# Norm weights spread by eight DMAs from SBUF to SBUF instead of six matmuls with six ACT copies, in an 8-core decoder-layer kernel

## Chip, cores and metric

The kernel runs on 8 cores of one Trainium2 chip, in float32 throughout. Each core runs the same program on its own 32 of the 256 sequence rows and reads all the weights itself; the cores exchange nothing. The metric is the device time in microseconds (us) of the slowest core. Before the change it is 858.47 us (median of 3 runs, 858.27 to 858.68).

## What is computed

One layer of a decoder trunk (DEPTH = 1, D = 2048, 256 rows, 256 memory rows). The reference, cut to its frame:

```
h = rmsnorm(x, g[0])
aq, ak, av, fz, iv, qz, gz = split(h @ w_in)            # seven blocks of 1024 columns
attn = dilated_attention(aq, ak, av, rel_bias)          # 8 heads, three dilated windows, relative bias
hg = hgrn2(fz, iv, qz, gz, lb, hg_norm)                 # gated recurrence, normed per head, times hg_norm, times silu(gz)
x = x + rmsnorm(concat([attn, hg]) @ w_out, g[1])
hc = rmsnorm(x, g[2]);  mn = rmsnorm(mem, g[3])
x = x + rmsnorm(cross_attention(hc @ w_cq, mn @ w_ckv) @ w_co, g[4])
hf = rmsnorm(x, g[5])
gate, up = split(hf @ w_gate_up)
x = x + rmsnorm((silu(gate) * up) @ w_down, g[6])
```

`rmsnorm(x, g)` is `x / sqrt(mean(x*x) + eps) * g`. The change is about five of the norm weights, g[1], g[2], g[4], g[5] and g[6], and about `hg_norm`.

## The kernel before

**Layout.** A core holds its 32 rows of 2048 as a tile of 128 partitions by 512: partition 32*j + r is row r, columns 512*j to 512*j + 511 (`TILES` = 4, `OWN` = 32, `NB` = 512). A norm weight must therefore stand in SBUF as [128, 512] with the same 512 numbers on all 32 partitions of a quarter j. `gains` is such a tile for five weights, [128, 5, 512]; `hg_gain` is [128, 256] for `hg_norm`. In DRAM they lie as `gain_rows`, 4 rows (one per quarter) of 2816 numbers, which one DMA of 44 KB (L760) brings to `gain_in` on partitions 0 to 3. `gain_in` is part of the scratch tile `early`, which `log_forget(0)` writes over (L788).

**The stream of weights.** SyncE (SP) issues all big loads in one written order, as granules of 1 MB (128 partitions by 8 KB; 0.75 MB for `w_gu_last`) into a ring of 11 slots. Ahead of a granule SP waits until its slot is free (`granule_used`) and until an earlier granule has landed (L309), so that 3 to 5 are on the way. The order is: x, then w_q and w_f mixed, w_k, w_gz and w_hv in two groups, w_av, w_out, w_cq, w_ck, w_cv, w_co, w_gu, w_down.

**TensorE (PE).** After x is normed and turned, a loop over 8 heads multiplies two or three w_q granules (L362) and then that head's w_f granule (L450), which gives the forget gates. In the rounds h = 0 to 5 one more matmul follows (L461): a [4, 128] selection matrix `sel` times `gain_in`, which puts one weight on all 128 partitions of the PSUM bank `low`. Each such matmul waits for ACT's copy of the one before. After round 7 come the recurrence's scores (`decay_scores`, which also use `low`), the attention, and from w_out on one product after another as granules land.

**ScalarE (ACT).** It issues its own small DMAs on a second DMA queue. In the head loop it takes exp of each gate (L805), in rounds 0 to 5 copies the spread weight out of `low` (L809), after rounds 1 and 2 issues four DMAs each that lay the relative bias out by diagonals from SBUF to SBUF (L816: 32 KB each, 32 rows of 1 KB read from one partition of `beta`), and after round 5 copies q and calls `log_forget(0)` (L821, L788). Nothing before the head mixing needs `hg_gain`, and nothing before the end of w_out needs `gains`.

These lines hold the part that the change replaces, on PE and on ACT:

```
if h == 0:
    pe.wait_ge(gain_landed, DMA); pe.wait_ge(sel_landed, DMA); pe.wait_ge(own_ready, 1)
else:
    pe.wait_ge(gain_copied, h)
nc.tensor.matmul(low[:, 0:GAIN_W[h]], sel[:, :], gain_in[:, h * NB:h * NB + GAIN_W[h]], ...)
...
act.wait_ge(gain_spread, h + 1)
nc.scalar.activation(to, low[:, 0:GAIN_W[h]], ACT.Copy).then_inc(gain_copied, 1)
```

Of the kernel before, what the change touches and what calls it, by code (L numbers as in the profile page):

```python
# [23 lines left out]
ACT = mybir.ActivationFunctionType  # L24
# [3 lines left out]
P = 128  # L28
D = 2048
SEQ = 256  # L30
OWN = SEQ // CORES
PAST = SEQ - OWN
TILES = P // OWN
KT = SEQ // P
DC = D // P
NB = D // TILES
# [4 lines left out]
DH = 128  # L41
HEAD_GROUPS = HEADS // TILES
# [14 lines left out]
DMA = 16  # L57
# [23 lines left out]


GAIN_OUT, GAIN_CQ, GAIN_CO, GAIN_FF, GAIN_Y, GAIN_HG = range(6)
GAIN_W = (NB,) * 5 + (HEAD_GROUPS * DH,)
NORMS = ("x", "o0", "o1", "y0", "r0", "mem", "y1", "r1", "y2")
SQUARES = ("x0", "x1", "o0", "o1", "y0", "r0", "mem0", "mem1", "y1", "r1", "y2")
SUMS = ("y0", "r0", "y1", "r1", "y2")
# [22 lines left out]
def trunk(nc, d, beta_dram, out):  # L110
    ctx = ExitStack()
    with ctx:
        def sb(name, shape, dt=F32):
            return ctx.enter_context(nc.sbuf_tensor(name, shape, dt))

        def sem(name):
            return ctx.enter_context(nc.semaphore(name))
# [7 lines left out]
        early = sb("early", [P, 8704])  # L125
        gains = sb("gains", [P, 5, NB])
        hg_gain = sb("hg_gain", [P, HEAD_GROUPS * DH])
        consts = sb("consts", [P, 3 * P + (LEVELS + 1) * OWN])
        sel = sb("sel", [TILES, P])
        onehot = sb("onehot", [REL_BUCKETS + 1, DISTANCES])  # L130
        rel = sb("rel", [REL_BUCKETS + 1, HEADS])
        beta = sb("beta_sb", [HEADS, DISTANCES])
# [27 lines left out]
        gate = b_own  # L160
        junk = q_rows
        g_row_x = early[0:1, 0:D]
        gain_in = early[0:TILES, 2048:2048 + sum(GAIN_W)]
        g_row_mem = early[0:1, 0:D]
        spare = early[:, 2560:2560 + SPARE * GRANULE].rearrange("p (n k) -> p n k", n=SPARE)
        tmp = early[:, 2048:2560]
# [17 lines left out]
        turned, mid, low, big = bank[0:2], bank[2], bank[3], bank[4:8]  # L184
# [7 lines left out]
        mem_landed = [sem(f"mem_landed{t}") for t in range(KT)]  # L192
        mask_rows_landed, rel_landed, gain_landed, g_x_landed, g_mem_landed = (
            sem("mask_rows_landed"), sem("rel_landed"), sem("gain_landed"), sem("g_x_landed"), sem("g_mem_landed"))
        onehot_landed, sel_landed = sem("onehot_landed"), sem("sel_landed")
        bias_rows_landed = [sem(f"bias_rows_landed{h}") for h in range(HEADS)]
        blank, ident_made, flip_made, same_made = sem("blank"), sem("ident_made"), sem("flip_made"), sem("same_made")
        masks_spread, masks_copied, own_turned, own_ready = (
            sem("masks_spread"), sem("masks_copied"), sem("own_turned"), sem("own_ready"))
# [1 line left out]
        ones_set, rel_one_set = sem("ones_set"), sem("rel_one_set")  # L201
        beta_done, beta_copied, bias_turned, bias_ready = (
            sem("beta_done"), sem("beta_copied"), sem("bias_turned"), sem("bias_ready"))
        gain_spread, gain_copied, g_x_spread, g_mem_spread = (
            sem("gain_spread"), sem("gain_copied"), sem("g_x_spread"), sem("g_mem_spread"))
        squared, summed, logged, normed = sem("squared"), sem("summed"), sem("logged"), sem("normed")
        x_gained, mem_rows_ready = sem("x_gained"), sem("mem_rows_ready")
        x_rows_ready = [sem(f"x_rows_ready{t}") for t in range(KT)]
# [113 lines left out]
        def _(pe):  # L322
# [80 lines left out]
            def next_operand(name, done):  # L403
# [8 lines left out]
                             start=True, stop=True).then_inc(masks_spread, 1)  # L412
# [8 lines left out]
            for j in range(TILES):  # L421
                mm = nc.tensor.matmul(tile(low, j), ident[:, P - OWN:P], rows[:, 1, j * NB:(j + 1) * NB],
                                      start=True, stop=True)
# [16 lines left out]
            for h in range(HEADS):  # L440
                for c in range(sum(Q_BY_HEAD[:h]), sum(Q_BY_HEAD[:h + 1])):
                    turn_wait(pe, f"h{c // 2}")
                    project(big[0], h_t[:, c, PAST:SEQ], G_Q[c], c == 0, c == DC - 1)
                w = granule(G_F[h])
                if h >= 2:
                    pe.wait_ge(fz_exp, h - 1)
                for c in range(DC):
                    if h == 0 and c % 2 == 0:
                        turn_wait(pe, f"h{c // 2}")
                    mm = nc.tensor.matmul(big[1 + h % 2][:, 0:SEQ], w[:, c * P:(c + 1) * P], h_t[:, c, :],  # L450
                                          start=c == 0, stop=c == DC - 1)
                mm.then_inc(granule_used, 1)
                if h < len(GAIN_W):

                    if h == 0:
                        pe.wait_ge(gain_landed, DMA)
                        pe.wait_ge(sel_landed, DMA)
                        pe.wait_ge(own_ready, 1)
                    else:
                        pe.wait_ge(gain_copied, h)  # L460
                    nc.tensor.matmul(low[:, 0:GAIN_W[h]], sel[:, :], gain_in[:, h * NB:h * NB + GAIN_W[h]],  # L461
                                     start=True, stop=True).then_inc(gain_spread, 1)
                if h == 6:
                    pe.wait_ge(q_rows_ready, 1)
                    turn("q", [q_rows[:, i * P:(i + 1) * P] for i in range(BC)])

                    for landed in bias_rows_landed:
                        pe.wait_ge(landed, DMA)
                    pe.wait_ge(mask_landed, DMA)
                    pe.wait_ge(beta_copied, 1)  # L470
                    pe.wait_ge(flip_made, 1)
                    nc.tensor.matmul(mid[:, :], flip, bias_rev[:, :, :].rearrange("p g s -> p (g s)"), start=True, stop=False)
                    spread(mid[:, :], key_mask[:, :], start=False).then_inc(bias_turned, 1)
# [52 lines left out]

            pe.wait_ge(gain_copied, len(GAIN_W))
            pe.wait_ge(k_past_ready, 1)  # L530
            pe.wait_ge(q_lev_ready, 1)
            decay_scores(0)
# [42 lines left out]
            for k in range(DC):  # L575
# [3 lines left out]
                g = k // TILES  # L579
# [21 lines left out]
            for c in range(DC):  # L601
                j, i = divmod(c, BC)
# [38 lines left out]
            for c in range(DC):  # L641
                j, i = divmod(c, BC)
# [60 lines left out]
        def _(act):  # L703
# [54 lines left out]
            act.dma_start(rel[0:REL_BUCKETS, :], d["rel_bias"]).then_inc(rel_landed, DMA)  # L758
            act.dma_start(onehot[:, :], d["onehot"]).then_inc(onehot_landed, DMA)
            act.dma_start(gain_in, d["gain_rows"]).then_inc(gain_landed, DMA)  # L760
            act.dma_start(sel[:, :], d["sel"]).then_inc(sel_landed, DMA)
            nc.scalar.preload_act_table_set("natural_log_exp_and_others")

            act.wait_ge(ones_set, 1)
# [19 lines left out]
            def log_forget(a):  # L784

                act.wait_ge(fz_sum, a + 1)
                hs = slice(TILES * a, TILES * (a + 1))
                nc.scalar.activation(logf[:, hs, :], gate_f[:, hs, :], ACT.Ln).then_inc(logf_ready, 1)  # L788
                act.wait_ge(logf_ready, a + 1)
                nc.scalar.activation(gate_f[:, hs, :], logf[:, hs, :], ACT.Exp, scale=-1.0).then_inc(f_ready, 1)  # L790
# [8 lines left out]
                nc.scalar.activation(lev[:, :, ns], lev[:, :, ns], ACT.Exp).then_inc(decay_ready, 1)  # L799


            act.wait_ge(g_x_spread, BC)
            for h in range(HEADS):
                act.wait_ge(granule_used, G_F[h] + 1)
                nc.scalar.activation(gate_f[:, h, :], big[1 + h % 2][:, 0:SEQ], ACT.Exp, scale=-1.0).then_inc(fz_exp, 1)  # L805
                if h < len(GAIN_W):
                    act.wait_ge(gain_spread, h + 1)
                    to = hg_gain[:, :] if h == GAIN_HG else gains[:, h, :]
                    nc.scalar.activation(to, low[:, 0:GAIN_W[h]], ACT.Copy).then_inc(gain_copied, 1)  # L809
                if h in (1, 2):  # L810

                    act.wait_ge(beta_copied, 1)
                    for head in range(TILES * (h - 1), TILES * h):
                        g, j = divmod(head, TILES)
                        row = beta[head:head + 1, 0:SEQ]
                        act.dma_start(bias_rev[OWN * j:OWN * (j + 1), g, :],  # L816
                                      bass.AP(tensor=row.tensor, offset=row.offset,
                                              ap=[list(row.ap[0]), [1, OWN], [1, SEQ]])).then_inc(
                            bias_rows_landed[head], DMA)
                if h == 5:  # L820
                    nc.scalar.activation(q_rows[:, :], big[0][:, :], ACT.Copy).then_inc(q_rows_ready, 1)  # L821

                    log_forget(0)
                if h == 6:
                    decays(0)

                    at, k = TURN_AT["q"]
                    act.wait_ge(turn_done[at], k + 1)
                    nc.scalar.activation(q_t[:, :].rearrange("p (j i t) -> p i j t", j=TILES, i=BC),
                                         turned[at][:, :].rearrange("p (i j t) -> p i j t", i=BC, j=TILES),  # L830
                                         ACT.Copy).then_inc(turn_copied[at], 1)
                    turn_wait(act, "q")
                    nc.scalar.activation(qz_e[:, :], q_t[:, HEADS * OWN:], ACT.Exp, scale=-1.0).then_inc(qz_exp, 1)
                    act.wait_ge(bias_turned, 1)
                    nc.scalar.activation(bias[:, :, :].rearrange("p g s -> p (g s)"), mid[:, :], ACT.Copy).then_inc(bias_ready, 1)
# [106 lines left out]
        def _(dve):  # L942
# [195 lines left out]
            nc.vector.tensor_scalar(gate_e[:, :], gate_e[:, :], 1.0, None, ALU.add).then_inc(gate_step, 1)  # L1138
            dve.wait_ge(gate_step, 1)
            nc.vector.reciprocal(gate_e[:, :], gate_e[:, :]).then_inc(gate_step, 1)  # L1140
            dve.wait_ge(gain_copied, len(GAIN_W))
            nc.vector.tensor_tensor(gate[:, :], gate[:, :], hg_gain[:, :], ALU.mult).then_inc(gate_step, 1)
            dve.wait_ge(gate_step, 3)
            nc.vector.tensor_tensor(gate[:, :], gate[:, :], gate_e[:, :], ALU.mult).then_inc(gate_step, 1)
# [180 lines left out]
```

## Time and profile before

| | |
|---|---|
| median of 3 runs | 858.47 us |
| the profiled execution | 857.78 us |
| its span on the slowest core (core 7) | 856.0 us |
| spans of the 8 cores | 851.8 to 856.0 us |
| DMA bytes | 286.39 MB, mean 335 GB/s |
| PE busy | 602.8 us (70%) |
| DVE, ACT busy | 75.1 us, 66.9 us |

The span runs from the first to the last instruction of the slowest core. Busy shares are of that span. The DMA share counts how much of the time of the core's 16 DMA engines was taken by packets. Queue q1 is SP's, q10 is ACT's, q8 and q14 carry instructions and tables.

### The profile page before, as it was taken

What the parts mean: (1) busy time and instruction counts of PE and PEld (TensorE: products, weight loads), DVE (VectorE), ACT (ScalarE), POOL (GpSimd) and SP (SyncE); (2) the same over time, 40 slices, a digit from 0 to 9 for tenths busy, and PEclk for the clock granted to TensorE, in tenths of its full rate; (3) what the DMA queues carried; (4) which work ended last, traced back from release to release, by engine and by line L of the source; (5) the groups of instructions that cost most, each with busy time, mean ns of one, the idle gap of its engine ahead of it and who ended that gap; (6) DMA issues with size and microseconds to landing.
All of it is one profiled execution on the core that took longest, in us unless ns stands there. A gap on an engine that the chain in (4) does not pass through costs nothing.

```text
span 856.0 us, 8256 instructions; the slowest of 8 cores (851.8 to 856.0 us)
## 1 busy us (share of the span) xinstructions
PE 602.8 (70%) x3595; PEld 211.3 (25%) x3595; DVE 75.1 (9%) x149; ACT 66.9 (8%) x129; POOL 2.8 (0%) x14
## 2 busy tenths in 40 slices
PE   4999988998577855875555665666566576566665
PEld 1666775785011211620011000100000010000000
DVE  2100561220020100100000000000000000000000
ACT  3200330210030000000000000000000000000000
POOL 1000000000000000000000000000000000000000
PEclk9999998999565578885557555555555555555555
DMA  9999999999999999999999999999999999999996
GB/s 287 343 346 347 328 337 325 345 341 340 328 345 345 330 342 346 345 333 339 343 343 338 336 341 346 337 332 337 347 341 341 335 343 341 334 329 339 342 315 229
DMA packets 42100, 286.39 MB, mean 335 GB/s; under 512 B 4742, under 2 KB 6347, under 8 KB 10444
## 3 DMA queue, kind: packets, MB, share of 16 engines
q1 hardware_dynamic: 41378, 285.37, 98.4%
q8 instruction: 28, 0.46, 0.2%
q10 hardware_dynamic: 688, 0.51, 0.2%
q14 instruction: 6, 0.05, 0.0%
HBM read 285.34 MB, written 0.26 MB: 334 GB/s over the span
## 4 chain that ended last, share of the span: by engine, by line
DMA 77%; PE 19%; DVE 1%; issue 1%; ACT 0%; SPq 0%; DVEq 0%; ACTq 0%
DMA ring<-in_w_gu 21%; DMA ring<-in_w_down 16%; DMA ring<-in_w_gu_last 8%; PE bank L450 7%; DMA ring<-in_w_cq 6%; DMA ring<-in_w_ck 6%; DMA ring<-in_w_out 6%; DMA ring<-in_w_co 6%; DMA ring<-in_w_av 4%; DMA ring<-in_w_cv 3%; PE bank L362 2%; PE bank L378 2%; PE bank L391 2%; PE bank L340 1%; PE bank L369 1%
## 5 line engine op out<-in xcount | busy, mean ns | idle before, releaser
L666 PE MATMUL bank<-ring,early 128*32 128x512 f32 (+1 forms) x768 | 162.6, 941 | 98.6 <-DMA ring<-in_w_gu 72.2
L362 PE MATMUL bank<-ring,early 128*32 128x512 f32 x600 | 141.6, 1042 | 78.7 <-DMA ring<-in_w_down 50.0
L666 PEld LDWEIGHTS bank<-ring,early 128*32 128x32 f32 x768 | 19.4, 138 | 238.7 <-DMA ring<-in_w_gu 166.8
L362 PEld LDWEIGHTS bank<-ring,early 128*32 128x32 f32 x600 | 15.5, 140 | 199.4 <-DMA ring<-in_w_down 112.8
L450 PE MATMUL bank<-h_t,ring 128*128 128x256 f32 x256 | 57.4, 382 | 0.0
L450 PEld LDWEIGHTS bank<-h_t,ring 128*128 128x128 f32 x256 | 48.0, 190 | 12.3 <-issue 6.1
L391 PE MATMUL bank<-att_t,rows 128*128 128x128 f32 x320 | 37.4, 277 | 1.0 <-DVE att_t L947 0.6
L391 PEld LDWEIGHTS bank<-att_t,rows 128*128 128x128 f32 x320 | 36.5, 193 | 2.5 <-issue 1.6
L369 PE MATMUL bank<-ring,early 128*32 128x512 f32 x128 | 21.8, 765 | 19.8 <-DMA ring<-in_w_ck 19.0
L362 PE MATMUL bank<-ring,mix_t 128*32 128x512 f32 x104 | 22.1, 945 | 12.7 <-DMA ring<-in_w_out 12.7
L369 PE MATMUL bank<-ring,wide_t 128*32 128x512 f32 x128 | 20.6, 769 | 8.6 <-DMA ring<-in_w_cv 8.6
L932 ACT ACTIVATE early<-bank 128x512 f32<-128x512 f32 (+1 forms) x3 | 1.7, 562 | 299.4 <-PE bank L666 299.4
L378 PE MATMUL bank<-h_t,wide_t 128*128 128x256 f32 x96 | 25.0, 414 | 0.0
L1198 DVE TENSOR_TENSOR early<-bank,early 128x512 f32<-128x512 f32 (+1 forms) x3 | 1.9, 647 | 253.2 <-ACT early L932 253.2
L378 PEld LDWEIGHTS bank<-h_t,wide_t 128*128 128x128 f32 x96 | 19.3, 209 | 7.2 <-issue 4.6
L981 DVE TENSOR_TENSOR early<-bank,gains 128x512 f32<-128x512 f32 x3 | 2.1, 691 | 203.9 <-ACT q_rows L742 203.9
L340 PE MATMUL bank<-consts,rows 128*128 128x128 f32 x64 | 13.3, 370 | 3.6 <-DVE rows L1010 3.1
L356 PE MATMUL bank<-early,ones 1*128 1x512 f32 x16 | 15.3, 1096 | 0.0
L362 PE MATMUL bank<-ring,h_t 128*32 128x512 f32 x128 | 15.0, 597 | 0.0
L742 ACT ACTIVATE q_rows<-bank 128x512 f32<-128x512 f32 (+1 forms) x5 | 2.3, 468 | 154.0 <-PE bank L362 78.8
L340 PEld LDWEIGHTS bank<-consts,rows 128*128 128x128 f32 x64 | 10.4, 194 | 9.6 <-DVE rows L1010 4.8
L340 PE MATMUL bank<-consts,wide 128*128 128x128 f32 x48 | 10.1, 366 | 2.8 <-DVE att_t L947 2.3
(145 smaller groups left out, 281.7 us busy)
## 6 DMA issues: line engine op xcount, KB each, us to landing
ring<-in_w_gu SPq DMA_DIRECT2D x64, 1024.0 KB, 12.3
ring<-in_w_down SPq DMA_DIRECT2D x43, 1024.0 KB, 12.1
ring<-in_w_gu_last SPq DMA_DIRECT2D x32, 768.0 KB, 11.6
ring<-in_w_q SPq DMA_DIRECT2D x16, 1024.0 KB, 12.9
ring<-in_w_cq SPq DMA_DIRECT2D x16, 1024.0 KB, 12.5
ring<-in_w_ck SPq DMA_DIRECT2D x16, 1024.0 KB, 12.6
ring<-in_w_cv SPq DMA_DIRECT2D x16, 1024.0 KB, 12.0
ring<-in_w_co SPq DMA_DIRECT2D x16, 1024.0 KB, 12.4
```

Source lines behind the costliest of these rows:

```text
L340: mm = nc.tensor.transpose(turned[at][:, n * P:(n + 1) * P], source, ident)
L356: return nc.tensor.matmul(to, ones[0:1, 0:P], rhs, start=start, stop=stop)
L362: mm = nc.tensor.matmul(tile(to, j), operand, w[:, j * NB:(j + 1) * NB], start=first, stop=last)
L369: mm = nc.tensor.matmul(tile(to, j), operand[:, OWN * j:OWN * (j + 1)], w[:, j * NB:(j + 1) * NB], start=first, stop=last)
L378: mm = nc.tensor.matmul(to[:, 0:SEQ], wide_t[:, c, :], h_t[:, c, :], start=c == 0, stop=c == DC - 1)
L391: mm = nc.tensor.matmul(big[n][:, i * P:(i + 1) * P], rows[:, t, c * P:(c + 1) * P], att_t[:, g % 2, t * P:(t + 1) * P], start=t == 0, sto ...
L450: mm = nc.tensor.matmul(big[1 + h % 2][:, 0:SEQ], w[:, c * P:(c + 1) * P], h_t[:, c, :], start=c == 0, stop=c == DC - 1)
L666: mm = nc.tensor.matmul(tile(to[half], k, width), op_t[:, i, OWN * j:OWN * (j + 1)], w[:, k * width:(k + 1) * width], start=c == 0, stop=c ...
L742: nc.scalar.activation(scratch, source, ACT.Square, accum_out=to_col).then_inc(squared, 1)
L932: nc.scalar.activation(gs[:, 0:width], big[2 * (s % 2)][:, 0:width], ACT.Silu).then_inc(silu_ready, 1)
L981: nc.vector.tensor_tensor(tmp, y, gains[:, k, :], ALU.mult).then_inc(post_scaled, 1)
L1198: nc.vector.tensor_tensor(hid[:, 0:width], big[2 * (s % 2) + 1][:, 0:width], gs[:, 0:width], ALU.mult).then_inc(hid_ready, 1)
```

## The change

PE's six selection matmuls, ACT's six copies, the matrix `sel`, its load and the waits between them are gone. In their place ACT, once it has copied `res` out of `low` and `gain_in` has landed, issues for each quarter j two DMAs from SBUF to SBUF: one reads the 2560 numbers of row j (one partition) 32 times over and writes them to 32 partitions of `gains`, the other does the same with the 256 numbers for `hg_gain`. ACT waits for all eight before `log_forget(0)`, and DVE before it uses `hg_gain`.

```diff
-                if h < len(GAIN_W):
-
-                    if h == 0:
-                        pe.wait_ge(gain_landed, DMA)
-                        pe.wait_ge(sel_landed, DMA)
-                        pe.wait_ge(own_ready, 1)
-                    else:
-                        pe.wait_ge(gain_copied, h)
-                    nc.tensor.matmul(low[:, 0:GAIN_W[h]], sel[:, :], gain_in[:, h * NB:h * NB + GAIN_W[h]],
-                                     start=True, stop=True).then_inc(gain_spread, 1)
...
-            pe.wait_ge(gain_copied, len(GAIN_W))
+            pe.wait_ge(own_ready, 1)
...
-            act.dma_start(sel[:, :], d["sel"]).then_inc(sel_landed, DMA)
...
+            act.wait_ge(gain_landed, DMA)
+            for j in range(TILES):
+                of, to = gain_in[j:j + 1, :], slice(OWN * j, OWN * (j + 1))
+                act.dma_start(gains[to, :, :].rearrange("p g n -> p (g n)"),
+                              bass.AP(tensor=of.tensor, offset=of.offset,
+                                      ap=[list(of.ap[0]), [0, OWN], [1, 5 * NB]])).then_inc(gains_spread, DMA)
+                act.dma_start(hg_gain[to, :],
+                              bass.AP(tensor=of.tensor, offset=of.offset + 5 * NB,
+                                      ap=[list(of.ap[0]), [0, OWN], [1, HEAD_GROUPS * DH]])).then_inc(gains_spread, DMA)
+
             act.wait_ge(g_x_spread, BC)
             for h in range(HEADS):
...
-                if h < len(GAIN_W):
-                    act.wait_ge(gain_spread, h + 1)
-                    to = hg_gain[:, :] if h == GAIN_HG else gains[:, h, :]
-                    nc.scalar.activation(to, low[:, 0:GAIN_W[h]], ACT.Copy).then_inc(gain_copied, 1)
...
+                    act.wait_ge(gains_spread, 2 * TILES * DMA)
                     log_forget(0)
...
-            dve.wait_ge(gain_copied, len(GAIN_W))
+            dve.wait_ge(gains_spread, 2 * TILES * DMA)
```

ACT's own order around the start of the head loop, before the change (`early<-bank` is the exp of a gate, `wide_t<-beta_sb` the bias DMAs):

```order
L782 ACTIVATE res<-bank 128x512 [waits own_turned]
L805 ACTIVATE early<-bank 128x256 [waits granule_used,g_x_spread]
L809 ACTIVATE gains<-bank 128x512 [waits gain_spread]
L805 ACTIVATE early<-bank 128x256 [waits granule_used]
L809 ACTIVATE gains<-bank 128x512 [waits gain_spread]
L816 DMA wide_t<-beta_sb 32x1x256 [waits beta_copied]
```

and with it:

```order
L769 ACTIVATE res<-bank 128x512 [waits own_turned]
L792 DMA gains<-early 32x1x2560 [waits gain_landed]
L795 DMA hg_gain<-early 32x1x256
L792 DMA gains<-early 32x1x2560
L795 DMA hg_gain<-early 32x1x256
L792 DMA gains<-early 32x1x2560
L795 DMA hg_gain<-early 32x1x256
L792 DMA gains<-early 32x1x2560
L795 DMA hg_gain<-early 32x1x256
L802 ACTIVATE early<-bank 128x256 [waits granule_used,g_x_spread]
L802 ACTIVATE early<-bank 128x256 [waits granule_used]
L809 DMA wide_t<-beta_sb 32x1x256 [waits beta_copied]
```

Eight DMAs now stand ahead of the first exp and ahead of the bias DMAs on the same queue. At `log_forget(0)` ACT's row of the change is

```order
L775 ACTIVATE early<-early 128x1024 [waits fz_sum,gains_spread]
```

with a wait on all eight that it didn't have. On PE the head loop before reads

```order
L362 MATMUL bank<-ring,h_t 32x512 x12
L450 MATMUL bank<-h_t,ring 128x256 x16
L461 MATMUL bank<-early,sel 128x512
L362 MATMUL bank<-ring,h_t 32x512 x8
L450 MATMUL bank<-h_t,ring 128x256 x16
L461 MATMUL bank<-early,sel 128x256
L450 MATMUL bank<-h_t,ring 128x256 x16
```

and with the change

```order
L360 MATMUL bank<-ring,h_t 32x512 x12
L448 MATMUL bank<-h_t,ring 128x256 x16
L360 MATMUL bank<-ring,h_t 32x512 x8
L448 MATMUL bank<-h_t,ring 128x256 x32
```

that is, the products of the granules follow one another with nothing between.

## Rows read from the trace of the kernel before

**Rows 1.** Page: the span in 40 slices, DMA share and GB/s; the queues

```profile
DMA  9999999999999999999999999999999999999996
GB/s 287 343 346 347 328 337 325 345 341 340 328 345 345 330 342 346 345 333 339 343 343 338 336 341 346 337 332 337 347 341 341 335 343 341 334 329 339 342 315 229
...
q1 hardware_dynamic: 41378, 285.37, 98.4%
```

**Rows 2.** The chain that ended last, pieces in order: start us, us, what

```profile
59.41 1.05 PE bank L461 x2
...
152.43 1.04 PE bank L369 x8
153.48 20.95 DMA ring<-in_w_av
...
838.62 8.53 DMA ring<-in_w_down
847.20 1.93 PE bank L362 x8
```

**Rows 3.** Lines L461 (PE, with its idle time before) and L809 (ACT): ns min/median/max

```profile
L461 PE MATMUL bank<-early,sel x12: 374/587/692, 37.6 to 91.4; 4*128 4x512 f32 x10, 4*128 4x256 f32 x2
...
  issue: 2.0, 6
...
L809 ACT ACTIVATE gains<-bank x5: 597/597/598, 38.8 to 82.2; 128x512 f32<-128x512 f32 x5
```

**Rows 4.** What SP's queue waited for, 0 to 200 us: us, times, longest

```profile
SPq L311 <- PE bank L484: 4.7, 2, 4.3
SPq L311 <- PE bank L369: 3.3, 4, 1.3
SPq L311 <- PE bank L521: 3.0, 2, 2.6
```

**Rows 5.** Windows: PE, PEld, DVE, ACT, POOL busy, PEclk, DMA share, GB/s

```profile
60.00:80.00 20.00, 20.00 (x112) 12.98 (x111) 0.69 (x1) 1.58 (x3) 0.00 (x0) 1.00 1.00 347
80.00:100.00 20.00, 20.00 (x96) 14.43 (x94) 5.89 (x22) 5.32 (x9) 0.00 (x0) 1.00 1.00 325
...
120.00:140.00 20.00, 17.20 (x285) 15.19 (x284) 8.51 (x23) 3.08 (x5) 0.00 (x0) 0.93 1.00 328
```

**Rows 6.** ACT in order of time, 28 to 93 us: start, us, what, idle before

```profile
29.06 0.57 ACT L782 ACTIVATE res<-bank 128x512 f32<-128x512 f32 x1
37.77 0.38 ACT L805 ACTIVATE early<-bank 128x256 f32<-128x256 f32 x1 [8.14 <-PE bank L450]
...
92.57 1.06 ACT L788 ACTIVATE early<-early 128x1024 f32<-128x1024 f32 x1
```

**Rows 7.** The bias DMAs: ns of one issue, first and last issue, landing

```profile
L816 ACTq DMA_DIRECT2D wide_t<-beta_sb x8: 509/597/609, 49.6 to 62.3; - x8
...
DMA to landing us min/median/max: 6.2/7.3/9.0
```

**Rows 8.** DMA queues at 54 to 57 us: packets, MB, share of 16 engines

```profile
DMA packets 264, 1.10 MB, mean 366 GB/s; under 512 B 54, under 2 KB 141, under 8 KB 141
...
q1 hardware_dynamic: 137, 1.01, 93.0%
q10 hardware_dynamic: 127, 0.09, 9.1%
```

**Rows 9.** The same at 65 to 68 us

```profile
q1 hardware_dynamic: 138, 1.01, 89.9%
q10 hardware_dynamic: 130, 0.09, 9.3%
q14 instruction: 1, 0.01, 0.7%
```

**Rows 10.** The same at 40 to 50 us, with no bias DMA under way

```profile
q1 hardware_dynamic: 462, 3.37, 99.8%
```

More of the change, by code:

```diff
@@ L83 @@
 GAIN_OUT, GAIN_CQ, GAIN_CO, GAIN_FF, GAIN_Y, GAIN_HG = range(6)
-GAIN_W = (NB,) * 5 + (HEAD_GROUPS * DH,)
+GAIN_COLS = 5 * NB + HEAD_GROUPS * DH
 NORMS = ("x", "o0", "o1", "y0", "r0", "mem", "y1", "r1", "y2")
@@ L128, in trunk @@
         consts = sb("consts", [P, 3 * P + (LEVELS + 1) * OWN])
-        sel = sb("sel", [TILES, P])
         onehot = sb("onehot", [REL_BUCKETS + 1, DISTANCES])
@@ L162, in trunk @@
         g_row_x = early[0:1, 0:D]
-        gain_in = early[0:TILES, 2048:2048 + sum(GAIN_W)]
+        gain_in = early[0:TILES, 2048:2048 + GAIN_COLS]
         g_row_mem = early[0:1, 0:D]
@@ L194, in trunk @@
             sem("mask_rows_landed"), sem("rel_landed"), sem("gain_landed"), sem("g_x_landed"), sem("g_mem_landed"))
-        onehot_landed, sel_landed = sem("onehot_landed"), sem("sel_landed")
+        onehot_landed = sem("onehot_landed")
         bias_rows_landed = [sem(f"bias_rows_landed{h}") for h in range(HEADS)]
@@ L203, in trunk @@
             sem("beta_done"), sem("beta_copied"), sem("bias_turned"), sem("bias_ready"))
-        gain_spread, gain_copied, g_x_spread, g_mem_spread = (
-            sem("gain_spread"), sem("gain_copied"), sem("g_x_spread"), sem("g_mem_spread"))
+        gains_spread, g_x_spread, g_mem_spread = sem("gains_spread"), sem("g_x_spread"), sem("g_mem_spread")
         squared, summed, logged, normed = sem("squared"), sem("summed"), sem("logged"), sem("normed")
```

## The prediction

> **What bounds the kernel now.** I read the slices first: the DMA share is 9 (90% or more) in 39 of 40 slices, and the rate stays between 315 and 347 GB/s from the second slice to the last but one [rows 1]. SP's queue alone holds the 16 DMA engines for 98.4% of the span. Then the chain of waits: up to 153.5 us it runs through PE, from there to 847.2 us through the landings of granules, and the last product begins with the last landing [rows 2]. A chain can go through PE early on and still not set the end; what decides is whether PE ever holds the loads back. The queue's own waits say hardly: SP waited for PE some 11 us in all in the first 200 us (4.7, 3.3 and 3.0, [rows 4]), with granules still on the way, and the DMA share in the windows there is 1.00 [rows 5]. So the end is set by when the last byte of 285 MB comes in. PE time saved early is slack; DMA engine time added anywhere is paid at the end.
>
> **What the change takes away.** Six selection matmuls. The view of their line has each as two passes of 0.59 us at the median, the chain shows 1.05 us per full one, and PE idled 0.33 us ahead of each (2.0 us over six) [rows 2, 3]: 5 x 1.05 + 0.7 + 2.0 = 8 us at most, 6 without the idle time. PE reaches round 7 of the head loop some 6 us earlier. That is worth nothing at the end by itself, as PE only gets further into its slack. ACT's six copies (0.6 us each, [rows 3]) and the 2 KB load of `sel` lie beside a busy stream and go at nothing; if their cover were gone they would be 4 us.
>
> **What it adds on ACT.** Eight issues of 0.6 us, by the bias DMAs' issues [rows 7]: 4.8 us. ACT sits idle from 29.6 to 37.8 us, waiting for PE's first w_f product [rows 6], so they end at about 34.5 us and delay nothing. The new wait stands ahead of `log_forget(0)`, reached at 92.6 us before [rows 6] and 6 us sooner now. Behind it are queued the exps of rounds 6 and 7, the turned q and the bias copy, for which PE waits in round 6 and at `decay_scores`. The eight transfers also stand ahead of the bias DMAs on ACT's queue. All of that matters only if the transfers take over 50 us.
>
> **What it adds on the DMA engines.** 4 x 32 x 2560 x 4 B = 1.31 MB for `gains`, 4 x 32 x 256 x 4 B = 0.13 MB for `hg_gain`, 1.44 MB together in 256 packets, 128 of them 10 KB long. No transfer of the trace is like this: 32 long reads of the same bytes in one partition. The nearest are the bias DMAs, SBUF to SBUF, 32 rows of 1 KB out of one partition.
>
> Lower bound: nothing. While they ran, q1 moved 1.01 MB in 3 us, 337 GB/s [rows 8, 9], and without them 3.37 MB in 10 us, 337 GB/s [rows 10]; their bytes came on top (366 GB/s in all).
>
> Middle: the bytes at the stream's own rate, 1.44 MB / 337 GB/s = 4.3 us.
>
> Upper bound: the rate at which one partition is read, with the weights standing behind it. In both stretches q10 moved 0.09 MB in 3 us, 30 GB/s, with four transfers queued [rows 8, 9]. At 30 GB/s, 1.44 MB take 48 us. Does the stream wait meanwhile? The shares of all queues add up to 102.1% and 99.9% [rows 8, 9], 99.8% alone [rows 10]: an engine carries one packet at a time, and the time it takes is the engine's, whichever queue it is from. With 1 KB packets that didn't hurt. A 10 KB packet that shares 30 GB/s with 15 others lasts 10240 B x 16 / 30 GB/s = 5.5 us, and all 16 engines get such packets at once, 8 each. Between them the weights get turns: 1.01 MB is 123 packets of 8 KB against 88 of 1 KB, 1.4 per small one [rows 8]. For 256 packets that makes 358 of 8 KB, 2.9 MB, worth 8.7 us of the stream at 337 GB/s. Cost: 48 - 8.7 = 39 us.
>
> I take the upper value. The middle would need the single partition to be read at over 300 GB/s, ten times what the row shows, and the row's 30 GB/s came out alike in two stretches. It is nearer in kind to the added transfers than a granule, which spreads over 128 partitions. What speaks against it: the row shows a rate that was reached, not that it is a ceiling.
>
> The Trainium skill, "SBUF — State Buffer", section "Door 1: The DMA port swizzle", says that it is a ceiling: partitions 0 to 3 lie behind one of 16 ports, and a transfer to them was measured at 27.6 GB/s. By that figure the 1.44 MB would take an estimated 52 us and the cost would be 43 us in place of 39.
>
> **The sum.** The profiled execution took 857.78 us (856.0 us of span and 1.8 around it), 0.7 under the median. 857.78 + 39 = 897; against the median of 858.47, **898 us**. Of that, PE, ACT and DVE contribute nothing: once the stream is held back PE runs out of granules, and what it saves is idle time. The transfers land at about 31 + 48 = 79 us, before ACT's new wait; if it is 100 us instead, the wait is still shorter than the delay of the granules.
>
> **The rivals.**
>
> *The bytes cost what bytes cost.* The transfers run at the stream's rate, or at 30 GB/s without holding the engines. For it: the bias DMAs, during which the stream lost nothing. Against it: their packets are a tenth as long. The price is 1 to 4.3 us; with 3, 861.5 us. Chance 0.29.
>
> *Free, no change.* The 16 engines moved 366 and not 337 GB/s while the bias DMAs ran [rows 8], so 29 GB/s were to be had beside the stream; at that rate the added bytes need 50 us and the time stays at 858.5. Chance 0.12. The Trainium skill, "DMA: Bandwidth & Descriptors", section "Where 436 GB/s comes from", speaks for this and against my forecast: loads from HBM are bound on the HBM side, copies within SBUF on the other, higher side, so the copies would fit in the gap. Rows 8 agree for 0.26 MB in short packets; no row shows it for long ones.
>
> *Faster.* PE's lag does cost something: at 80 to 100 and 120 to 140 us the rate is 325 and 328 GB/s in place of 347 [rows 5], 0.82 MB or 2.4 us short, and SP waited for PE at L484, L369 and L521 about then [rows 4]. If that is the cause and PE comes 6 us earlier, the 2.4 us are won; with free transfers that gives 856.1 us. It decides only if the transfers cost under 0.7 us. Against it: the DMA share there is 1.00. Chance 0.05.
>
> *It doesn't do what it says* isn't open here: PE's and ACT's new orders are short and plain.
>
> **How the numbers follow.** A measurement of this kernel can tell about 0.2%, 1.7 us. Forecast 0.54, bytes 0.29, free 0.12, faster 0.05. Of "bytes" some 0.03 stays within 1.7 us. Faster 0.05, within 0.2% 0.15, slower 0.80. The likeliest case has its own range: at 25 GB/s the transfers would take 58 us and cost 49; with twice as many turns for the weights the cost falls to 30. That is 888 to 908, and down to 870 if only some engines are held. The range of 8 in 10 must take in the second case as well, so it runs from 860 to 910 us and most of its middle is empty.
>
> **What would show it.** If right: the slices from about 31 to 80 us fall from 345 GB/s to under 100 with the DMA share still 9; q10's share of the engines rises to over 4%, with 1.44 MB more; a `gains` DMA needs tens of us to land; PE idles on w_q and w_f granules there; the rest of the trace is the same, some 39 us later. Wrong in the second case's favour: the slices stay above 300 and the eight transfers land within 10 us or so. Wrong in the third's: 366 GB/s in those slices. Wrong altogether: the time falls, and SP's waits on PE are gone.

## The result: slower by 4.5%, and the profile after

The changed kernel takes 896.66 us (median of 9 executions), the kernel before 858.47 us (median of the 7 undisturbed of 10). The ratio is 1.0454, with a 95% interval of 1.0425 to 1.0483, so the change costs 38 us by the medians and 39 by the ratio. The forecast was 898 us in a range of 860 to 910. In some executions, called disturbed below, two or more cores show a lower mean granted TensorE clock and end later; every time given for the kernel before is a median of undisturbed executions.

The page after, the same rows as [rows 1], the first slices above all:

```profile
DMA  8998999999999999999999999999999999999996
GB/s 277 221 108 173 342 345 340 337 337 338 339 338 341 340 342 340 341 339 340 340 343 334 341 339 339 337 339 340 342 326 344 343 345 325 339 332 333 342 329 230
...
q10 hardware_dynamic: 1064, 1.96, 4.8%
```

Three slices of 22.4 us have lost their rate (221, 108 and 173 GB/s) while the DMA share in them stayed at 8 and 9: the engines are nearly as busy as ever and move half the bytes, in the middle slice a third. From the fifth slice on all is as before. Against [rows 1] the second to fourth slice lack 122, 238 and 174 GB/s, together (122 + 238 + 174) x 22.4 us = 12 MB, which the stream needs 35 us to make up: nearly the whole cost. Before, q10 had 0.51 MB and 0.2%; it has 1.45 MB more and 4.6% of the engines' time more, 41 us of the 895.2 us span.

In windows (PE, PEld, DVE, ACT, POOL busy, PEclk, DMA share, GB/s) the hole looks like this:

```profile
30.00:40.00 10.00, 10.00 (x64) 6.80 (x60) 0.00 (x0) 0.53 (x2) 0.00 (x0) 1.00 1.32 202
40.00:50.00 10.00, 9.38 (x52) 6.29 (x44) 0.00 (x0) 0.00 (x0) 0.00 (x0) 1.00 0.90 85
50.00:60.00 10.00, 0.00 (x0) 0.00 (x0) 0.00 (x0) 0.00 (x0) 0.00 (x0) 0.71 0.90 129
60.00:70.00 10.00, 1.94 (x8) 0.23 (x8) 0.00 (x0) 0.00 (x0) 0.00 (x0) 0.50 0.94 84
70.00:80.00 10.00, 1.94 (x8) 0.23 (x8) 0.00 (x0) 0.66 (x2) 0.00 (x0) 0.50 1.28 146
```

PE works off the granules it has until 50 us and then has none; its granted clock, 1.00 while it was busy, falls to 0.50 (1.2 GHz, the lower of its two levels) and is at 1.00 again at 100 to 140 us, when it has work. (A share over 1.00, as in the first and last window, probably comes from long packets being counted where they begin.) The queues in the stretch of the added transfers, 32 to 78 us, answer to [rows 8 to 10]:

```profile
q10 hardware_dynamic: 309, 1.30, 80.8%
q1 hardware_dynamic: 595, 4.31, 23.2%
```

In 46 us q10 moved 1.30 MB, 28 GB/s, and had the engines for 81% of the time; the weights moved 4.31 MB, in a quarter of the time.

What SP waited for from 30 to 110 us (us, times, longest) were landings of w_q and w_f granules and nothing else; in the whole stretch it never waited for PE to free a slot:

```profile
SPq L307 <- DMA ring<-in_w_q: 74.3, 9, 30.9
```

ACT in order of time, against [rows 6], shows something that wasn't foreseen:

```profile
29.66 0.58 ACTq L792 DMA_DIRECT2D gains<-early  x1
29.96 0.57 ACT L769 ACTIVATE res<-bank 128x512 f32<-128x512 f32 x1
...
31.65 3.23 ACTq L795 DMA_DIRECT2D hg_gain<-early  x1
34.90 13.91 ACTq L792 DMA_DIRECT2D gains<-early  x1
...
65.03 5.28 ACTq L795 DMA_DIRECT2D hg_gain<-early  x1
70.41 0.38 ACT L802 ACTIVATE early<-bank 128x256 f32<-128x256 f32 x1 [39.89 <-issue]
```

From the fourth on (at 31.65 us), an issue holds ACT for 3 to 14 us. The first exp, at 37.8 us before, comes at 70.4 us. Whether that or the held engines cost the time is what one of the experiments asks.

### The profile page after: what moved, and what is told of

Read it like the earlier page. It is cut to its first block, busy times and chain, and to the rows that moved or that the text cites. A ratio compares the mean times of both kernels' runs of the same rounds, so it can differ in the third digit from the quotient of the medians.

```text
span 895.2 us, 8233 instructions; the slowest of 8 cores (892.8 to 895.2 us)
## 1 busy us (share of the span) xinstructions
PE 598.8 (67%) x3583; PEld 210.3 (23%) x3583; DVE 75.1 (8%) x149; ACT 63.4 (7%) x123; POOL 2.7 (0%) x14
## 3 DMA queue, kind: packets, MB, share of 16 engines
q10 hardware_dynamic: 1064, 1.96, 4.8%
## 4 chain that ended last, share of the span: by engine, by line
DMA 87%; PE 7%; another core or an unknown queue 3%; SPq 1%; DVE 1%; issue 1%; ACT 0%; DVEq 0%
DMA ring<-in_w_gu 22%; DMA ring<-in_w_down 15%; DMA ring<-in_w_q 8%; DMA ring<-in_w_gu_last 8%; DMA ring<-in_w_cq 6%; DMA ring<-in_w_out 5%; DMA ring<-in_w_ck 5%; DMA ring<-in_w_co 5%; DMA ring<-in_w_av 4%; DMA ring<-in_w_cv 3%; PE bank L448 2%; PE bank L389 2%; DMA ring<-in_w_hv 1%; DMA ring<-in_w_gz 1%; DMA ring<-in_w_f 1%
## 5 line engine op out<-in xcount | busy, mean ns | idle before, releaser
L360 PE MATMUL bank<-ring,early 128*32 128x512 f32 x600 | 136.7, 1009 | 79.7 <-DMA ring<-in_w_down 51.0
L448 PE MATMUL bank<-h_t,ring 128*128 128x256 f32 x256 | 59.9, 395 | 12.7 <-DMA ring<-in_w_f 12.7
L448 PEld LDWEIGHTS bank<-h_t,ring 128*128 128x128 f32 x256 | 50.1, 198 | 26.6 <-DMA ring<-in_w_f 17.2
L360 PE MATMUL bank<-ring,mix_t 128*32 128x512 f32 x104 | 24.3, 1024 | 15.2 <-DMA ring<-in_w_out 15.2
L367 PE MATMUL bank<-ring,early 128*32 128x512 f32 x128 | 21.6, 758 | 18.9 <-DMA ring<-in_w_ck 18.2
L360 PE MATMUL bank<-ring,h_t 128*32 128x512 f32 x128 | 17.3, 656 | 22.7 <-DMA ring<-in_w_q 22.7
```

The source lines that it names most:

```text
L360: mm = nc.tensor.matmul(tile(to, j), operand, w[:, j * NB:(j + 1) * NB], start=first, stop=last)
L367: mm = nc.tensor.matmul(tile(to, j), operand[:, OWN * j:OWN * (j + 1)], w[:, j * NB:(j + 1) * NB], start=first, stop=last)
```

## The experiments

**Theory.** Reads out of partitions 0 to 3 share one way out of some 28 to 30 GB/s. A packet that waits for it holds its engine, all 16 have such packets, and the stream behind them stands still. **Rivals:** copies within SBUF, or long packets, are slow wherever they read; ACT, held by its issues, delays PE and so the ring; each partition has a limit of its own, not the group.

**1. The same DMAs out of DRAM.**

```diff
-                of, to = gain_in[j:j + 1, :], slice(OWN * j, OWN * (j + 1))
+                of, to = d["gain_rows"][j:j + 1, :], slice(OWN * j, OWN * (j + 1))
...
```

> The same eight DMAs at the same place with the same 256 packets of 10 KB and 1 KB, but each reads its row 32 times from DRAM (gain_rows) and not from one partition of SBUF. Theory (reads out of one partition run at 30 GB/s together and hold all 16 engines): the cost is the bytes alone, 1.44 MB at 337 GB/s = 4.3 us, so 862 to 863 us, and a 10 KB packet takes some 0.4 to 0.6 us. Rival 1 (long packets, or eight DMAs on ACT's queue ahead of the bias DMAs, are the trouble, wherever they read): 890 us or more, as with the change. Rival 2 (HBM reads of the same few bytes are as slow as a partition): also 890 or more, with packets of several us.

Measured: 866.62 us against 857.43, ratio 1.0107 (1.0047 to 1.0167). The two undisturbed of the four executions took 863.92 and 863.82 us, 6.4 us over the kernel before and 1 us over what was expected. So some 32 of the 38 us hang on where the DMAs read. In the page of its slowest core q10 has

```profile
q10 hardware_dynamic: 1064, 1.96, 0.9%
```

with the same 1064 packets and 1.96 MB as the change and 0.9% of the engines in place of 4.8%: 0.7% more than before, 6.1 us of the 868.2 us span, next to a cost of 6.4. (The edit also takes the partition out of the source's access pattern.) Long packets by themselves, and eight DMAs ahead of the others on ACT's queue, are out as the cause.

**2. From SBUF, but from 32 partitions.**

```diff
-                of, to = gain_in[j:j + 1, :], slice(OWN * j, OWN * (j + 1))
...
+                of = rows[to, :, :].rearrange("p t n -> p (t n)")
+                act.dma_start(gains[to, :, :].rearrange("p g n -> p (g n)"), of[:, 0:5 * NB]).then_inc(gains_spread, DMA)
```

> The eight DMAs still go from SBUF to SBUF with the same bytes, packets and targets, but each reads 32 partitions, one packet from each (rows of x in place of the norm weights, so the weights g1, g2, g4, g5, g6 and hg_norm are replaced by other numbers). Theory (one source partition): cost 2 to 4 us, 861 to 863 us, gains DMAs land within 12 us. Rival (any copy from SBUF to SBUF of this size is slow): 890 us or more. If 32 partitions share some of what one partition is limited by, in between: 865 to 875 us.

Measured: 868.2 us against 857.43, ratio 1.0113 (1.0068 to 1.0157); q10 again has 0.9%. Three of the four executions were disturbed; the fourth took 864.63 us, 7.2 us over the kernel before and above the expected 861 to 863. SBUF as a source holds the engines no longer than DRAM does, if 32 partitions give the bytes.

**3. Issued by GpSimd, so that ACT is free.**

```diff
+            pool.wait_ge(own_ready, 1)
+            pool.wait_ge(gain_landed, DMA)
...
-                act.dma_start(gains[to, :, :].rearrange("p g n -> p (g n)"),
+                pool.dma_start(gains[to, :, :].rearrange("p g n -> p (g n)"),
```

> The same eight DMAs, from the same four partitions, issued by GpSimd (idle by then) after res is copied, so that ACT is not held up by issuing. Theory (the engines are held by the packets): the time stays at 890 to 900 us, the granules' rate falls to about 100 GB/s for 40 us just as before, and ACT's first exp comes early. Rival (ACT, held by its issues for 35 us, delays the exps, PE and so the ring): 860 to 865 us.

Measured: 901.36 us (one execution). ACT's first exp comes at 39.4 us, and the time doesn't fall:

```profile
39.44 0.38 ACT L793 ACTIVATE early<-bank 128x256 f32<-128x256 f32 x1 [8.14 <-PE bank L448]
...
49.21 37.33 ACTq L800 DMA_DIRECT2D wide_t<-beta_sb  x4
```

The added queue, now q0, holds the engines at least as long:

```profile
q0 software_dynamic: 320, 1.44, 5.1%
```

That ACT is held is a result of the held engines, not the cause: here it is the bias DMAs, queued behind the others, whose four issues take 37 us. So ACT is free only up to 49 us in this kernel, and the experiment alone would leave the rival half standing. With SP's waits in the changed kernel it falls, and in this one they are the same from 30 to 110 us: for landings alone, never for PE.

**4. Packets of 2 KB.** 20 DMAs of 512 columns for `gains`, weight by weight, and in each the four quarters.

```diff
+            for piece in range(5 * NB // 512):
+                for j in range(TILES):
...
+                    act.dma_start(gains[to, :, :].rearrange("p g n -> p (g n)")[:, 512 * piece:512 * (piece + 1)],
```

> The gains in 20 DMAs of 512 columns (640 packets of 2 KB in place of 128 of 10 KB), same bytes, same source partitions 0 to 3. Theory: the source still gives 30 GB/s, 48 us in all, but the weights get 1.4 packets of 8 KB per packet of the added DMAs: (640 + 128) x 1.4 x 8 KB = 8.8 MB, 26 us of the stream, so the cost falls from 38 to 22 us: 876 to 886 us. Rival (no turns by packet; what counts is the time that one partition needs): 895 us as before. Rival (only long packets hurt, the partition isn't limited): 861 to 863 us.

Measured: 897.92 us, one execution, disturbed on cores 6 and 7; the other six have spans of 879.0 to 885.2 us, against 850 to 856 on the same chip before, 28 us more. That is some 886 us, the upper end of what was expected; the cost had been put at 22. Core 2, 35 to 55 us:

```profile
q10 hardware_dynamic: 406, 0.56, 56.4%
q1 hardware_dynamic: 510, 3.74, 44.9%
```

The source gives 0.56 MB in 20 us, 28 GB/s as before. The weights now get 3.74 MB in 20 us where they got 4.31 in 46: shorter packets give them more turns. Core 2 in 40 slices, and what SP waited for there up to 220 us:

```profile
GB/s 287 277 235 218 339 345 281 288 335 344 342 327 338 342 345 329 343 344 345 323 349 343 347 326 344 344 345 329 344 345 341 339 342 335 335 334 338 346 317 238
...
SPq L309 <- PE bank L472: 9.4, 2, 8.9
```

The second to fourth slice lack 65, 114 and 125 GB/s against the same core before, 6.7 MB or 20 us, close to the 22. The rest is a second hole that the changed kernel doesn't have: slices 7 and 8 lack 44 and 55 GB/s, 6.5 us, and SP waited for PE 26 us in all up to 220 us, where it was 4 us on this core before. PE, dry of granules at 50 to 60 us, is behind when the stream is back; that this is why it holds the ring up is argued, not tested.

**5. Experiment 4 with the four rows on partitions 0, 4, 8 and 12.**

```diff
-        gain_in = early[0:TILES, 2048:2048 + GAIN_COLS]
+        gain_in = [early[4 * j:4 * j + 1, 2048:2048 + GAIN_COLS] for j in range(TILES)]
...
-            act.dma_start(gain_in, d["gain_rows"]).then_inc(gain_landed, DMA)
+            for j in range(TILES):
+                act.dma_start(gain_in[j], d["gain_rows"][j:j + 1, :]).then_inc(gain_landed, DMA)
```

> As the kernel with 20 short gains DMAs (e4_p512), but the four rows of norm weights lie on partitions 0, 4, 8 and 12 in place of 0, 1, 2 and 3 (four loads in place of one). The DMAs follow one another weight by weight and quarter by quarter, so DMAs of several quarters are under way together. Theory A (a group of neighbouring partitions shares one way out, and partitions four apart don't): the rate out of SBUF rises two to four times, a 2 KB packet takes 0.1 to 0.35 us in place of 0.61, and the cost falls from 28 us to between 6 and 16: 864 to 874 us. Theory B (each partition has its own limit, or all of SBUF shares one when one row is read by many engines): no difference, 882 to 888 us on the cores with a full clock.

Measured: 860.97 us against 857.05, ratio 1.0048 (1.003 to 1.0066), 4 us in place of 28, less than the 6 to 16 expected. Core 2 in the same stretch, 35 to 55 us:

```profile
q1 hardware_dynamic: 800, 5.79, 84.1%
q10 hardware_dynamic: 799, 1.09, 17.8%
```

The added queue moves twice the bytes (55 GB/s) in a third of the engines' time. Apart from four small loads in place of one, nothing differs from experiment 4 but the place of the source rows.

**6. Only `hg_gain` by DMA** (128 packets of 1 KB; the five others keep their matmuls).

```diff
-                if h < len(GAIN_W):
+                if h in BY_MATMUL:
```

with `BY_MATMUL` the five gains, and the four `hg_gain` DMAs of the change.

> Only hg_gain comes by DMA (four DMAs, 128 packets of 1 KB, 0.13 MB, from partitions 0 to 3); the five gains keep their matmuls and copies. By the ledger that the first runs gave (cost = the time that the added packets hold the 16 engines, divided by 16): bias DMAs' packets of the same form took 0.05 us in the kernel before, so 128 x 0.05 / 16 = 0.4 us and no more: 858 to 859 us, the same within what can be measured. Rival (any read out of partitions 0 to 3 by 32 costs its time at 30 GB/s): 0.13 MB / 30 GB/s = 4.4 us, 862.4 us.

Measured: 857.02 us against 857.05, ratio 1.0001 (0.9992 to 1.0011). Here the packets are short and few, and they go between the weights even out of partitions 0 to 3. This is what the bias DMAs had shown in [rows 8, 9].

**7. Two of the five gains by DMA** (128 packets of 4 KB; the edit is that of experiment 6 with `BY_MATMUL = (2, 3, 4, 5)`).

> Two of the five gains come by DMA (four DMAs, 128 packets of 4 KB, 0.52 MB, from partitions 0 to 3), the other three and hg_gain by matmul and copy. Theory (28 GB/s out of the partitions, each of 16 engines held meanwhile except for the turns of the weights): a packet takes 4096 x 16 / 30 GB/s = 2.2 us when all engines are at it, 1.7 to 2.2 in the mean, so the cost is 128 x 1.7 to 2.2 / 16 = 14 to 18 us: 872 to 876 us. Rival (the cost goes by bytes, 0.4 of 38 us): 873 too, so this run tells only whether the cost grows in proportion; against a threshold below which nothing is lost (859 us).

Measured: 868.61 us against 857.05, ratio 1.014 (1.0109 to 1.0172), 11.6 us, below the expected 14 to 18. q10 has 1.7%, 1.5% more than before, 13 us. For 36% of the change's bytes it pays 30% of its price. There is no threshold at this size. 13 us over 128 packets and 16 engines are 1.6 us for a packet, where 1.7 to 2.2 had been set down.

**8. Rows laid out in DRAM for 128 partitions.**

```diff
+            act.dma_start(gains[:, :, :].rearrange("p g n -> p (g n)"), d["gain_wide"][:, 0:5 * NB]).then_inc(gains_spread, DMA)
+            act.dma_start(hg_gain[:, :], d["gain_wide"][:, 5 * NB:]).then_inc(gains_spread, DMA)
```

> The rows are laid out 32 times each in DRAM and come in two DMAs of 128 partitions (1.31 and 0.13 MB) at the same place on ACT's queue; the same 256 packets of 10 KB and 1 KB as with the change. Reads from DRAM in quarters cost 5.8 us, with 10 KB packets of 0.67 us each. Theory (those 0.67 us come from 16 engines writing to only 32 partitions at a time; the bytes alone are worth 4.3 us): a 10 KB packet takes 0.48 us, its share at the stream's rate, and the time is 862.4 us, 1.5 below e1_dram. Rival (it is the reading): 0.67 us per packet and 864 us as e1_dram. PE's six matmuls and their waits are gone here too, so if PE's 6 us were worth anything it would come in below 862.

Measured: 862.04 us against 857.05, ratio 1.0066 (1.004 to 1.0092); q10 has 0.7%. Two DMAs of 128 partitions cost 5 us and the bytes alone 4.3. Against experiment 1's 6.4 us the share is smaller by 0.2% of the span, 1.7 us, about as expected, but the intervals of the two ratios overlap, so that writing to 32 partitions at a time costs something stays likely and isn't shown. This is still 5 us slower than the six matmuls.

**9. The rows on partitions 0, 32, 1 and 33** (experiment 5 with these four).

> As e5_apart (four loads, 20 short gains DMAs), but the four rows lie on partitions 0, 32, 1 and 33 in place of 0, 4, 8 and 12. The Trainium skill's table in "SBUF — State Buffer", section "Door 1: The DMA port swizzle", puts partitions 0 to 3 and 32 to 35 behind the same port. If that table holds for reads, this kernel is back at the cost of e4_p512 in spite of rows 32 partitions apart: 28 us, 2 KB packets of 0.6 us, cores with a full clock at 879 to 886 us of span. If distance in partitions is what counts, it stays at e5_apart's 861 us with packets of 0.10 us (or up to 870 us, as only two groups are used).

Measured: 885.95 us against 856.75, ratio 1.0341 (1.0318 to 1.0364), 29 us; q10 has 3.6% of the engines. At 35 to 55 us:

```profile
q10 hardware_dynamic: 425, 0.59, 64.1%
q1 hardware_dynamic: 428, 3.11, 37.6%
```

That is 30 GB/s, as in experiment 4. Rows 32 partitions apart are as bad as neighbours, rows 4 apart are not, and the four small loads are no cause, as both kernels have them. The second hole is here too (SP waited for PE 20 us up to 220 us, and slice 8 is at 260 GB/s): some 6 of the 29 us are its. The Trainium skill, "SBUF — State Buffer", section "Door 1: The DMA port swizzle", puts partitions 0 to 3 and 32 to 35 behind one port and 4, 8 and 12 behind three others. The runs agree for reads: 0, 1, 32 and 33 behave as 0 to 3 do.

**10. The change's own long DMAs with rows on 0, 4, 8 and 12.**

> The change's own eight DMAs with 10 KB packets, but the rows on partitions 0, 4, 8 and 12. An engine takes its two packets of quarter 0, then of quarter 1, and so on, so at first all 16 engines read quarter 0's row at once, later they spread. Theory (what counts is how many engines read behind one way out at the same time): better than the change, far worse than e5_apart: packets of 2 to 5 us, cost 15 to 38 us, 873 to 895 us. Rival (rows apart are enough, whatever the packets' length and order): 861 to 864 us. Rival (10 KB packets out of one partition are slow by themselves): no gain, 895 us.

Measured: 881.39 us against 856.75, ratio 1.0288 (1.0265 to 1.0311), 24.6 us. Better than the change, far from experiment 5. A likely reason, only argued, is that with two packets of 10 KB per engine in each DMA most engines read the same row at the same time; q10's 1.07 MB at 32 to 62 us, 36 GB/s, is nearer to the 28 of one way out than to experiment 5's 55. Place alone doesn't free the stream; with short packets in mixed order it does.

**11. Neither matmuls nor DMAs** (`gains` and `hg_gain` set to 1.0 by GpSimd).

> Neither matmuls nor DMAs: gains and hg_gain are set to 1.0 by GpSimd at the start, gain_rows isn't loaded (the weights g1, g2, g4, g5, g6 and hg_norm are replaced by ones). This prices what PE's and ACT's saving is worth alone. Theory (PE is in its slack, the stream sets the end): no difference from the kernel before, 857 to 858 us against 857 to 858. Rival (PE's lag costs the stream something at 80 to 140 us): 854.5 to 856 us.

Measured: 856.05 us against 856.75, ratio 1.0008 (0.9981 to 1.0034). PE's six matmuls, ACT's copies and their waits are worth 0.7 us by the medians, which is within what can be told apart, and not more than 1.6 us by the interval. They do cost SP waits for PE, 12 us before and 3 us here up to 200 us, of which the longest is

```profile
SPq L309 <- PE bank L472: 1.8, 2, 1.5
```

but nearly all of that is covered by the granules on the way.

**The ledger.** The added queue's share of the engines, less the 0.2% that q10 had before, times the span, against the measured cost:

| kernel | share added | of the span | cost |
|---|---|---|---|
| the change | 4.6% | 41 us | 38 us |
| 1, DRAM | 0.7% | 6.1 us | 6.4 us |
| 2, 32 partitions | 0.7% | 6.1 us | 7.2 us |
| 3, GpSimd | 5.1% | 46 us | 44 us |
| 4, 2 KB | 3.2% | 29 us | 28 us |
| 5, apart, 2 KB | 0.6% | 5.2 us | 3.9 us |
| 6, hg_gain only | 0.1% | 0.9 us | 0 |
| 7, two gains | 1.5% | 13 us | 11.6 us |
| 8, 128 partitions | 0.5% | 4.3 us | 5.0 us |
| 9, 0, 32, 1, 33 | 3.4% | 30 us | 29 us |
| 10, apart, 10 KB | 3.1% | 27 us | 24.6 us |

(The shares are of each page's slowest core, to 0.1%, which is 0.9 us; costs are differences of medians, for 1 and 2 of the undisturbed executions, for 3 of one, for 4 of spans.) For DMAs at this place in this kernel the time that they hold the engines, divided by 16, gives the cost within 3 us. For 4 and 9 that is partly chance: some 6 us of their cost are the second hole, in which SP waited for PE, and the weights' own share fell by about as much (93.0% and 94.2% of the spans on q1, 833 us, where it was 842 us before).

## Why the prediction came out

*The bound.* Right. The stream sets the end, and the PE time that the change saves is worth 0.7 us at the median (experiment 11). The rival by which PE's lag costs 2.4 us is not borne out: that lies outside the interval, which ends at 1.6. The dip at 80 to 100 us in [rows 5] stands without the matmuls too (322 GB/s), that at 120 to 140 us doesn't (344 in place of 328), on a core where SP's waits for PE fell from 12 to 3 us.

*The bytes on the DMA engines, and the choice of the upper bound.* Right in mechanism, and the total in part by luck. The term was 48 us of transfer, less 8.7 us of turns for the weights. Measured in 32 to 78 us: 28 GB/s in place of 30, so 51 us for 1.44 MB, and 4.31 MB for the weights beside 1.30 MB, which is 4.8 beside 1.44 MB in place of the 2.9 MB forecast, 14 us of stream at 337 GB/s. 51 - 14 = 37 where 48 - 8.7 = 39 was set down: two sizes were each off, by 3 and by 5 us, and the errors nearly cancel. The packet of 10 KB was put at 5.5 us; q10's 80.8% of 16 engines over 46 us are 595 us for 1.30 MB, about 127 packets' worth, 4.7 us each.

*That the row's rate was a ceiling.* The row couldn't show it. Experiments 4, 5 and 9 do: with packets of 2 KB the rate out of partitions 0 to 3 stays at 28 GB/s, out of 0, 1, 32 and 33 it is 30, and it rises to 55 GB/s when the rows lie 4 partitions apart.

*The step on ACT.* Wrong. That the issues "end at about 34.5 us and delay nothing" was worked out with 0.6 us per issue, from DMAs that met no full queue. They took until 70.3 us and put the first exp off by 33 us. No cost of it shows: PE had no granules from 50 us on anyway, and SP never waited for PE in the stretch.

*The rivals.* "The bytes cost what bytes cost" describes experiments 1, 2, 5 and 8 (4 to 7 us), not the change. "Free" is what experiment 6 shows, for 0.13 MB in short packets and for no more than that. The rule behind it (the Trainium skill, "DMA: Bandwidth & Descriptors", section "Where 436 GB/s comes from") doesn't carry over to 1.44 MB beside this stream: even the copies within SBUF of experiments 5 and 2 cost 4 and 7 us. A likely reason is in [rows 10]: the weights already have the engines for 99.8% of the time, so there is hardly a gap to fit into.

*What would show it.* The slices were to fall "to under 100" GB/s from 31 to 80 us; they fell to between 84 and 202 in windows of 10 us; the weights got more turns than forecast. The rest came as listed: q10 at 4.8%, a `gains` DMA 28.4 us to landing, PE without granules.

## What to carry to other kernels

Where the DMA engines are full, price a DMA by how long its packets hold an engine, not by its bytes: rows that stand in partitions 0 to 3 and are each read out 32 times cost 38 us here where their bytes at the stream's rate are 4.3. If such a spread must be a DMA, lay the source rows on partitions of different groups (0, 4, 8 and 12 here) and keep the packets short and mixed; look also for a second hole behind the first, where an engine that was starved is now late; here, six matmuls on an engine that had slack were better than every form that carried the gains.

## What the hardware showed beyond that

- A DMA issue isn't always short. With packets stuck in the engines, one on ACT's queue held ACT for 13.9 us, and with GpSimd issuing the spread four bias DMAs took ACT 37 us; [rows 7] had 0.6 us each.
- Queues aren't separate: 1.3 MB stuck on q10 left q1 the engines for 23% of the time (32 to 78 us), and from GpSimd's queue the same transfers left it 11.5% (40 to 80 us).
- The same 1.44 MB out of SBUF, 1.31 MB of it in 2 KB packets, cost 28 us or 4 us, by whether the four source rows lay on partitions 0 to 3 or on 0, 4, 8 and 12.
